# Two-layer trunk on eight cores: boundaries between couples joined to the steps, bonus sums in another bank, an addition moved to GpSimd, and a reordered second half of layer 2

## The chip, the cores and the metric

The kernel runs as one program on the 8 cores of one Trainium2 chip. Each core has five engines with a queue each: TensorE (PE, with its weight loads listed apart as PEld), VectorE (DVE), ScalarE (ACT), GpSimd (POOL) and SyncE (SP, which only starts transfers here). The engines are told what to wait for by semaphores; the program has a layer of named ticks over them: `x.wait_ge('dve', 'kt2', c, i)` waits until DVE has finished the instruction that was given the name `kt2` for couple `c`, index `i`. The metric is the device time of one execution in microseconds (us), on the slowest core; the kernel's time is the median over executions.

## The reference, cut to what matters

Two layers of a diffusion trunk, run on each core over 2048 tokens of 1024 channels: four cores hold a 2048-token request (two per request, one of them in turned order, each delivering half of the outputs), four hold 256-token requests. No core waits for another.

Layer 1 is a convolution mixer and a bidirectional RWKV-7 mixer side by side:

```
kk = heads(kf * k_k);  kk = kk / maximum(sqrt(sum(kk * kk, -1)), 1e-12)
k_mod = heads(kf * (1 + (iclr - 1) * k_a))          # iclr = sigmoid(low rank), one per direction
step: s_kk = s . kk ;  s = s * w - s_kk (kk * a) + v k_mod ;  o = s . r
o = unorient(o)                                      # sum of both directions
gn = (o - mean) * rsqrt(var + eps) * ln_w + ln_b     # group norm over 64 channels of a head
bonus = sum(r * k_mod * r_k, over direction and channel) * v
o_wkv = (gn + bonus) * silu(zw);  y = concat(o_conv, o_wkv) @ w_out
```

Then a gated residual, a second RMSNorm (scale and shift), and layer 2, gated linear attention in both directions with 4 heads of 128 x 256 state, an output norm, a gate, an output projection, a residual and a final RMSNorm.

## The kernel before, in words

**Stages.** Up to 393 us come the modulation, the first norm, the convolution mixer and its part of the output. Then RWKV in four *couples* (c = 0 to 3) of 256 channels, which are 4 heads or 2 pairs `p` of heads. Then the output projection with the second norm, and layer 2.

**A couple's boundary.** `pe_proj_krkk` projects k (two pairs by four token quarters `t4`, `kp`), then r (`rp`), each of these 16 *column groups* being 8 matmuls of 128x512 into one of the six banks `RB`. The norm of kk runs along with r, in eight tiles i (128 x 512): DVE scales k (`kt0`), ACT squares it (`kt1`), PE sums over a head by a block matrix (`kk`), DVE clamps (`kt2`), ACT takes ln and exp (`act_norm_kk`), POOL multiplies (`kkf`). `KTS` is the table of their buffers: two sets of three tiles, so tile i waits for tile i-2. Beside it runs the group norm of the couple before, in four quarters: POOL multiplies bonus sums with v into the one tile `BVG` (`bv`); ACT squares (`gsq`); DVE takes sums, mean and variance in `GST` (`dve_gn_a`, ends with `gc`); ACT takes the root (`grs`); POOL scales (`gsc`, 2.05 us in the rows below); DVE adds (`dve_gn_b`, ends with `xn`) into one of two `XNB`. POOL does `bv` and `gsc` of a quarter one after the other in `pool_gn`, after every second kk tile. Then `pe_end` transposes the result and projects the gate zw (8 column groups more), ACT applies the gate's function (`act_end`), DVE multiplies (`wy`, lines 1044 to 1049), and `pe_proj_v` computes v in eight groups of small matmuls, evacuated by ACT and DVE in turn (`v`, in `Vs`).

**The steps.** Blocks n of 256 columns go through: low-rank matmul (`pe_lora`, into bank `PJ`, which `claim` lets it take only when the evacuations of the block before are done), ACT's tanh for decay and gate (`act_gate`: `th`, `ta`), a scaled gate (`act_gg`), DVE's addition of 1 to the tanh and a scan (`dve_cum`), ACT's two exponentials (`act_exps`), POOL's operands (`pool_km`, `pool_opnd`: `ff`, `ko`, `ao`, `ro`), DVE's (`dve_b1`, `dve_b2`: `t1b`, `bo`, `pr`), and `pe_bonus`, eight matmuls of 64x1 that sum `pr` over the channels into four columns of `PJ`, from which `dve_bon` copies them into `BON`. Four blocks are a prologue; then 34 steps i = -2 to 31 per couple run for both directions and both pairs at once, in a software pipeline: block n = i+6, scores of chunk b = i+2 (`scb`, `sck`), levels of a triangular inverse for a = i+1 and b (`pe_level`, evacuated by ACT as `pp` and by DVE as `tk`), and the state step i (`z0`, `uu`, `ss`, outputs `oo` in bank `CH1`, columns 0 to 255). `Oa` collects the outputs: ACT copies those of i < 16 (`ob`), DVE adds those of i >= 16. In every step each engine's order is written out by hand: `pe_step`, `act_step`, `dve_step`, `pool_step`. Weights of the next couple are fetched by POOL's queue in steps 0 to 7 (`pool_wk`) and 28 (`pool_w2`).

**The second norm.** For each quarter `t4` the output projection (`pe_wo`) feeds `dve_x2` (residual), ACT's squares and PE's sums (`pe_ss1`); then x times 1/rms goes through two buffers `NTN`: POOL multiplies even channel tiles and DVE writes them to `HT`, DVE multiplies odd ones and ACT writes them.

**Layer 2.** Units of projections fill a two-part loop over 16 chunks (`UA` in the first, `UB` in the second part). For a chunk the state is scaled and copied to `SBG` by four ACT copies (`act_sb`, tick `gsb`, each with a factor per partition), `pe_kv` and `pe_o` use it, `dve_d` updates the state. Gates of later chunks (`pe_gate`, `act_ggate`, `act_es`, `dve_cs`, `pool_prep`) run ahead. In the second part the outputs of both directions are summed (`os`), squared, normalised (`grs`), multiplied with the gate (`yt`), transposed in two halves (`pe_gtr`, bank `TRB`) and evacuated (`act_yev`). In round i this last part is done for the chunk c+1 of the round before, and `pe_gtr` of the two halves stands between the units.

Nothing plans the order: it is the order in the program, engine by engine, and the waits written beside each instruction.

Of the kernel before, what the change touches and what calls it, by code (L numbers as in the profile page):

```python
# [118 lines left out]
def program(nc, ticks):  # L119
# [49 lines left out]
    GST = sb("GST", [128, 64])  # L169
# [51 lines left out]
    BVG = E[:, 7936:8960]  # L221
    XNB = [eb(a, 512).rearrange("p (k a v) -> p k a v", k=8, a=2) for a in (8960, 7168)]
# [34 lines left out]
    NTN = [ef(14080, 512), ef(14592, 512)]  # L257
# [332 lines left out]

    def pe_proj_krkk(pe, c):
        n = 0
        for p in range(2):
            pe.wait_ge('dma', 'wk', c, p)
            for t4 in range(4):
                pe_col(pe, RB[n % 6], WKS[p], t4, ('act', 'k', c, p, t4), 'kp', c, p, t4)
                n += 1
        for p in range(2):
            pe.wait_ge('dma', 'wk', c, 2 + p)
            for t4 in range(4):  # L600
                pe_col(pe, RB[n % 6], WKS[2 + p], t4, ('act', 'r', c, p, t4), 'rp', c, p, t4)
                n += 1
                i = 4 * p + t4
                pe.wait_ge('act', 'kt1', c, i)
                claim(pe, RB[n % 6], ('dve', 'kt2', c, i))
                mm(pe, PS[RB[n % 6]][:], BDm, KTS[i % 2][1], True, True).then_inc(*pe.tick('kk', c, i))
                n += 1

    KBANK = {}
    n_ = 0  # L610
    for p_ in range(2):
        for t_ in range(4):
            KBANK[('k', p_, t_)] = RB[n_ % 6]
            n_ += 1
    for p_ in range(2):
        for t_ in range(4):
            KBANK[('r', p_, t_)] = RB[n_ % 6]
            KBANK[('kk', p_, t_)] = RB[(n_ + 1) % 6]
            n_ += 2
# [120 lines left out]
    def pe_so(pe, c, i):  # L740
# [8 lines left out]
        claim(pe, CH1, ('act', 'ob', c, i) if i < 16 else ('dve', 'ob', c, i))  # L749
        for u, (z, p) in enumerate(UZ):  # L750
# [9 lines left out]
    def pe_step(pe, c, i):  # L760
# [4 lines left out]
        pe_bonus(pe, c, n - 1) if n <= 32 else None  # L765
# [5 lines left out]
        pe_so(pe, c, i) if C else None  # L771
        pe_bkt(pe, c, b) if B else None
# [5 lines left out]
    def pe_end(pe, c):  # L778

        for i in range(8):  # L780
# [6 lines left out]
            for q in range(8):  # L787
                for h in range(2):
                    m = mm(pe, PS[bank][hs(h), q * 64:(q + 1) * 64], XNB[t4 % 2][hs(h), q, p, :], IDB[hs(h), hs(h)], True, True)
            m.then_inc(*pe.tick('tr', c, i))  # L790

    def pe_wkv(pe):
# [50 lines left out]
    def act_kt1(act, c, i):  # L843
        act.wait_ge('dve', 'kt0', c, i)
        if i >= 2:
            act.wait_ge('pe', 'kk', c, i - 2)
        act.h.activation(out=KTS[i % 2][1], in_=KTS[i % 2][0], func=ACT.Square).then_inc(*act.tick('kt1', c, i))

# [6 lines left out]
    def act_norm_kk(act, c, i):  # L855
        t = KTS[i % 2][2]
# [3 lines left out]
        act.h.activation(out=t, in_=t, func=ACT.Exp, scale=-0.5).then_inc(*act.tick('kr', c, i))  # L860

# [6 lines left out]

    def act_gn_rs(act, c, t4):
        v = GST[:, 16:32]  # L870
        act.wait_ge('dve', 'gv', c, t4)
        act.h.activation(out=v, in_=v, func=ACT.Ln, bias=EPS[:, 1:2], scale=1.0).then_inc(*act.tick('gln', c, t4))
        act.wait_ge('act', 'gln', c, t4)
# [1257 lines left out]
```

## Time and profile before

| | |
|---|---|
| median of 3 executions | 2520.31 us (2519.47 to 2559.83) |
| profiled execution | 2509.64 us |
| its span, slowest core (core 2) | 2508.1 us |
| spans of the eight cores | 2493.9 to 2508.1 us |
| mean granted TensorE clock | 0.821 to 0.835 |
| busy, core 2: PE / PEld | 1784.1 (71%) / 1187.3 us (47%) |
| busy, core 2: DVE / ACT / POOL | 1464.6 (58%) / 1238.1 (49%) / 988.2 us (39%) |

The page and the trace are of one execution on core 2. A line number of a profile row is that of the helper that issues the instruction (`L273` is `mm`, every matmul; `L287` is `tt`, two-input products and sums; `L284` is `ts1`, tensor with one scalar; `L277` and `L278` are the copies of ACT; `L290` is `stt`), so rows are told apart by tiles and shapes: `E` and `G` are large shared buffers, `T` the tiles `T512`, `ps` the PSUM banks, `CF` the constants with the block matrix (its f32 matmul leaves two records), `VEC` the per-channel vectors, `FT` the factors of a chunk's end. "issue" is time in which the engine waited for nothing the profile shows.

### The profile page before, as it was taken

Reading aid. Unit: us, or ns where it says so; the run is one execution under the profiler, and the core shown is the slowest. Engines: PE = TensorE matmul, PEld = TensorE weight load, DVE = VectorE, ACT = ScalarE, POOL = GpSimd, SP = SyncE. Lnnn points to the kernel's source line nnn. Section 1 sums busy time; section 2 is a strip of 40 time slices with the busy share of each in tenths; the row PEclk is TensorE's granted clock in tenths of the full one; section 3 lists DMA queues with packets and bytes.
Section 4 is the critical chain, followed back from the end, with each engine's and each line's share of the span. In section 5 each row is a group of like instructions: output and inputs, shape, how many; then the busy total and the mean of one; then the engine's idle time right before and its main releaser. Section 6 shows DMA issues by size and latency. Waiting matters only on the chain.

```text
span 2508.1 us, 88103 instructions; the slowest of 8 cores (2493.9 to 2508.1 us)
## 1 busy us (share of the span) xinstructions
PE 1784.1 (71%) x35222; PEld 1187.3 (47%) x35304; DVE 1464.6 (58%) x3023; ACT 1238.1 (49%) x2554; POOL 988.2 (39%) x1383
## 2 busy tenths in 40 slices
PE   1599998577777557677665677756777768598656
PEld 0244443366664246566344566624666643244322
DVE  1576542377773557776346677544677765447445
ACT  2422212467664346665335676433666633457653
POOL 0433321466551346554226665223555531313200
PEclk9899999778787867877786787777678779799877
DMA  9265442010000002000000100000000035301402
GB/s 263 84 151 134 73 119 78 2 30 9 8 8 8 4 7 37 6 8 13 3 5 13 31 8 8 12 0 5 6 15 8 8 70 191 67 23 29 126 18 76
DMA packets 40834, 110.61 MB, mean 44 GB/s; under 512 B 4304, under 2 KB 10960, under 8 KB 37232
## 3 DMA queue, kind: packets, MB, share of 16 engines
q1 hardware_dynamic: 28288, 73.90, 9.0%
q0 software_dynamic: 12144, 31.07, 7.5%
q8 instruction: 286, 4.69, 0.8%
q14 instruction: 116, 0.95, 0.1%
HBM read 110.85 MB, written 25.17 MB: 54 GB/s over the span
## 4 chain that ended last, share of the span: by engine, by line
PE 49%; issue 13%; ACT 12%; DVE 12%; POOL 10%; DMA 2%; DVEq 0%; ACTq 0%; SPq 0%; POOLq 0%
PE ps L273 49%; POOL E L287 6%; ACT E L277 5%; DVE E L287 3%; DVE E L290 2%; DMA E<-ada 2%; POOL G L287 2%; DVE G L287 1%; DVE T L1577 1%; ACT E L919 1%; POOL T L287 1%; ACT E L920 1%; POOL FT L287 1%; DVE HT L281 1%; DVE T L284 0%
## 5 line engine op out<-in xcount | busy, mean ns | idle before, releaser
L273 PE MATMUL ps<-E 64*64 64x64 bf16 (+1 forms) x22592 | 754.1, 219 | 282.0 <-ACT E L277 110.3
L273 PEld LDWEIGHTS ps<-E 64*64 64x64 bf16 x22592 | 661.0, 129 | 372.0 <-issue 363.8
L277 ACT ACTIVATE E<-ps 128x512 bf16<-128x512 f32 (+2 forms) x1088 | 534.8, 520 | 470.2 <-PE ps L273 457.1
L287 POOL TENSOR_TENSOR E<-G,E 128x256 f32<-128x256 bf16 (+2 forms) x288 | 257.5, 894 | 461.6 <-ACT E L908 306.0
L287 DVE TENSOR_TENSOR E<-ps,E 128x256 bf16<-128x256 f32 (+1 forms) x704 | 302.9, 443 | 138.3 <-PE ps L273 125.6
L287 DVE TENSOR_TENSOR E<-ps,CB 128x512 bf16<-128x512 f32 (+1 forms) x400 | 229.3, 600 | 175.5 <-PE ps L273 174.6
L273 PE MATMUL ps<-G,E 64*64 64x64 bf16 (+1 forms) x3544 | 293.9, 229 | 35.9 <-DVE BON L1112 13.5
L273 PE MATMUL ps<-HT,E 128*128 128x512 bf16 x1189 | 270.1, 385 | 34.8 <-ACT E L277 12.2
L273 PEld LDWEIGHTS ps<-G,E 64*64 64x64 bf16 (+1 forms) x3544 | 203.6, 126 | 65.6 <-issue 53.5
L273 PE MATMUL ps<-HT,G 128*128 128x512 bf16 x803 | 212.7, 416 | 20.6 <-ACT E L880 17.6
L273 PEld LDWEIGHTS ps<-HT,E 128*128 128x128 bf16 x1216 | 119.4, 99 | 180.4 <-issue 45.4
L273 PEld LDWEIGHTS ps<-HT,G 128*128 128x128 bf16 x832 | 85.3, 106 | 141.8 <-issue 70.1
L287 POOL TENSOR_TENSOR E<-E,FT 128x256 f32<-128x256 f32 x128 | 108.8, 850 | 65.6 <-DVE E L287 61.1
L290 DVE SCALAR_TENSOR_TENSOR E<-E 128x256 bf16<-128x256 f32 x128 | 56.8, 443 | 121.4 <-ACT E L920 120.4
L277 ACT ACTIVATE G<-ps 128x512 bf16<-128x512 f32 (+1 forms) x138 | 68.9, 500 | 113.0 <-PE ps L273 112.2
L287 POOL TENSOR_TENSOR E<-E,ID 128x256 bf16<-128x256 bf16 x128 | 85.5, 668 | 94.2 <-DVE E L287 42.2
L273 PE MATMUL ps<-OB,E 128*128 128x512 bf16 x501 | 112.4, 383 | 5.5 <-DVE G L290 4.9
L287 POOL TENSOR_TENSOR FT<-E,MSK 128x4 f32<-128x4 f32 x128 | 54.4, 425 | 151.5 <-ACT E L920 150.9
L273 PE MATMUL ps<-IDB,E 64*64 64x64 bf16 (+1 forms) x2656 | 89.7, 207 | 29.5 <-DVE E L287 15.9
L1065 DVE TENSOR_TENSOR_SCAN E<-CB,E 128x256 f32<-128x256 bf16 x128 | 94.8, 741 | 13.6 <-DVE E L284 0.5
L287 POOL TENSOR_TENSOR E<-E 128x256 bf16<-128x256 f32 x128 | 101.8, 796 | 0.0
L273 PE MATMUL ps<-ONEB,E 64*64 64x1 bf16 x1024 | 44.6, 183 | 75.8 <-DVE E L290 75.5
(172 smaller groups left out, 2642.3 us busy)
## 6 DMA issues: line engine op xcount, KB each, us to landing
E<-ada SPq DMA_DIRECT2D x48, 512.0 KB, 6.1
x<-G SPq DMA_DIRECT2D x48, 256.0 KB, 2.2
G<-xT SPq DMA_DIRECT2D x8, 1024.0 KB, 21.3
E<-ewt POOLq DMA_DIRECT2D x32, 256.0 KB, 8.9
G<-ewt POOLq DMA_DIRECT2D x32, 256.0 KB, 4.1
G<-x SPq DMA_DIRECT2D x8, 1024.0 KB, 10.7
E<-ewout POOLq DMA_DIRECT2D x2, 2048.0 KB, 17.3
o_wkv<-E SPq DMA_DIRECT2D x32, 128.0 KB, 1.7
```

The costliest lines, as they stand in the source:

```text
L273: return pe.h.matmul(out, lhsT, rhs, start=start, stop=stop)
L277: return act.h.activation(out=out, in_=in_, func=ACT.Copy)
L281: return e.h.tensor_scalar(out=out, in0=a, scalar1=s1, scalar2=s2, op0=op0, op1=op1)
L287: return e.h.tensor_tensor(out=out, in0=a, in1=b, op=op)
L290: return e.h.scalar_tensor_tensor(out=out, in0=a, scalar=s, in1=b, op0=op0, op1=op1)
L919: act.h.activation(out=EN[0][:, :, 1:65], in_=cs, func=ACT.Exp, scale=-HLAM).then_inc(*act.tick('en', c, n))
L920: act.h.activation(out=EN[1][:, :, 1:65], in_=cs, func=ACT.Exp, scale=HLAM).then_inc(*act.tick('ep', c, n))
L1065: dve.h.tensor_tensor_scan(out=CSU, data0=CB[:, B_RS:B_RS + 256], data1=TH, initial=0.0, op0=ALU.mult, op1=ALU.add).then_inc(*dve.tick('cs ...
L1577: dve.h.tensor_tensor_scan(out=Ta[:], data0=CB[:, B_RST:B_RST + 512], data1=Tb[:], initial=0.0, op0=ALU.mult, op1=ALU.add).then_inc(*dve.t ...
```

## The change

1. **KTS** has six pairs of tiles instead of two sets of three; `kt2` and the norm are written over the square's tile. kt0 of tile i waits for POOL's product of tile i-6.
2. **Boundary orders.** `KRO` lists the 24 units of k, kk and r: kk tiles begin after four groups of k, with the banks in that order. v is projected before `pe_end`, so the gate and `wy` come last. `GST`, `BVG` are double, `XNB` has four tiles. `pool_gn` is split into `pool_bv` and `pool_gsc`, and the orders of ACT, DVE and POOL are rewritten. v's evacuations wait for the `bv` of their own quarter.
3. **Last boundary.** All of the group norm first, then all gates and `wy`.
4. **Steps.** The bonus sums go to columns 256 to 259 of bank `CH1`, their matmuls after the outputs, DVE's copy after `b2`; the copies and additions of the outputs wait for the bonus matmuls, the outputs for the bonus copy. The addition of 1 to tanh (`sig`) is done by POOL at the head of `pool_km`.
5. **Second norm.** Eight `NTN` buffers; DVE multiplies tiles 1, 2, 4, 5, 7 (ACT writes them), POOL 0, 3, 6 (DVE writes them).
6. **Layer 2.** The state copies are one POOL product of 128 x 1024 (`pool_sb`), whose factor is a broadcast over columns. In the second part a chunk's normalisation, transposes and evacuations are done in its own round; the second half of a transpose goes to the gate's bank `GBK` for c >= 2.

```diff
-    KTS = [[T512[0][:], T512[1][:], T512[2][:]], [E[:, 4096 + 512 * k:4608 + 512 * k] for k in range(3)]]
+    KTS = [(T512[2 * k][:], T512[2 * k + 1][:]) for k in range(2)] + [(ef(a, 512), ef(a + 512, 512)) for a in (2048, 3072, 4096, 5120)]
+    KRO = [('k', 0, 0), ('k', 0, 1), ('k', 0, 2), ('k', 0, 3), ('kk', 0, 0), ('k', 1, 0), ('kk', 0, 1), ('k', 1, 1), ('kk', 0, 2), ('k', 1, 2),
+           ('kk', 0, 3), ('k', 1, 3), ('kk', 1, 0), ('r', 0, 0), ('kk', 1, 1), ('r', 0, 1), ('kk', 1, 2), ('r', 0, 2), ('kk', 1, 3), ('r', 0, 3)] + [('r', 1, t) for t in range(4)]
     def pe_bonus(pe, c, n):
-        claim(pe, PJ, ('dve', 'bon', c, n))
+        if n or c:
+            pe.wait_ge('dve', 'bon', *((c, n - 1) if n else (c - 1, 31)))
...
-                m = mm(pe, PS[PJ][hs(h), q:q + 1], PRB[hs(h), q * 64:(q + 1) * 64], ONEB[hs(h), 0:1], True, True)
+                m = mm(pe, PS[CH1][hs(h), 256 + q:257 + q], PRB[hs(h), q * 64:(q + 1) * 64], ONEB[hs(h), 0:1], True, True)
     (pe_step)
-        pe_bonus(pe, c, n - 1) if n <= 32 else None
         pe_level(pe, c, a, 2) if A else None
...
         pe_so(pe, c, i) if C else None
+        pe_bonus(pe, c, n - 1) if n <= 32 else None
     (pe_wkv)
             pe_proj_krkk(pe, c)
+            pe_proj_v(pe, c)
             pe_end(pe, c - 1) if c else None
-            pe_proj_v(pe, c)
     (dve_cum)
-        dve.wait_ge('act', 'th', c, n)
-        ts1(dve, TH, TH, 1.0, ALU.add).then_inc(*dve.tick('sig', c, n))
-        dve.wait_ge('dve', 'sig', c, n)
+        dve.wait_ge('pool', 'sig', c, n)
     (dve_wkv)
+            ga(0)
+            for i in range(3):
+                dve_kt0(dve, c, i)
+            gb_(0)
+            for i in range(3, 8):
+                dve_kt0(dve, c, i)
+                dve_kt2(dve, c, i - 4) if i >= 4 else None
+                ga(1) if i == 5 else None
+            gb_(1)
+            dve_kt2(dve, c, 4)
+            dve_kt2(dve, c, 5)
+            ga(2)
+            dve_kt2(dve, c, 6)
+            dve_kt2(dve, c, 7)
+            gb_(2)
+            ga(3)
+            gb_(3)
             dve_v(dve, c)
+            for i in range(8) if c else ():
+                dve_wy(dve, c - 1, i)
     def pool_km(pool, c, n):
         z, p, blk, bs = blk_of(n)
+        pool.wait_ge('act', 'th', c, n)
+        ts1(pool, TH, TH, 1.0, ALU.add).then_inc(*pool.tick('sig', c, n))
         pool.wait_ge('act', 'gg', c, n)
     (pool_wkv)
+            bv(0)
+            gsc(0)
+            bv(1)
             for i in range(8):
                 pool_kkf(pool, c, i)
-                if c and i % 2 == 1:
-                    pool_gn(pool, c - 1, i // 2)
+                gsc(1) if i == 2 else None
+                bv(2) if i == 4 else None
+                gsc(2) if i == 5 else None
+            bv(3)
+            gsc(3)
-    NTN = [ef(14080, 512), ef(14592, 512)]
+    NTN = [T512[k][:] for k in range(4)] + [ef(8192 + 512 * k, 512) for k in range(4)]
+    NDA, NPD = (1, 2, 4, 5, 7), (0, 3, 6)
     (pool_sb, for act_sb)
-        for h in range(4):
-            if z or c:
-                act.wait_ge('dve', 'gd', z, c + (1 if z else -1), h)
-            acopy(act, SBG[m % 2][:, hv(h)], DG[z][:, hv(h)], fidx(z, c, h)).then_inc(*act.tick('gsb', z, c, h))
+        h4 = lambda ap: ap.rearrange("p (h v) -> p h v", h=4)
+        tt(pool, h4(SBG[m % 2]), h4(DG[z]), bass.AP(FT, 36 + 4 * c if z else 4 * c, [[132, 128], [1, 4], [0, 256]]), ALU.mult).then_inc(*pool.tick('gsb', z, c))
     (pe_prog, second part)
-            pe_gate(pe, 20 + i) if i < 4 else None
             pe_kv(pe, 1, c)
+            pe_gate(pe, 20 + i) if i < 4 else None
+            pe_o(pe, 1, c)
             for u in UB[i][0:2]:
                 pe_unit(pe, u)
-            pe_o(pe, 1, c)
-            pe_gtr(pe, c + 1, 0) if i else None
+            pe_ta(pe, 20 + i) if i < 4 else None
             for u in UB[i][2:4]:
                 pe_unit(pe, u)
-            pe_gtr(pe, c + 1, 1) if i else None
-            pe_ta(pe, 20 + i) if i < 4 else None
+            pe_gtr(pe, c, 0)
+            pe_gtr(pe, c, 1)
     (pool_prog)
+        pool_sb(pool, 0, 0)
         for i in range(8):
...
+            pool_sb(pool, 0, i + 1) if i < 7 else None
+            pool_gout(pool, i) if i % 2 else None
             pool_prep(pool, n)
-            pool_gout(pool, i) if i % 2 else None
```

## Rows read from the trace of the kernel before

**Rows 1.** Page, part 4: the chain that ended last, shares by engine.

```profile
PE 49%; issue 13%; ACT 12%; DVE 12%; POOL 10%; DMA 2%; DVEq 0%; ACTq 0%; SPq 0%; POOLq 0%
```

**Rows 2.** Busy by stretch: us, busy (x) PE PEld DVE ACT POOL, clock, DMA share, GB/s.

```profile
406.40:456.10 49.70, 37.66 (x211) 16.86 (x214) 9.56 (x17) 24.04 (x41) 10.91 (x14) 1.00 0.08 11
507.00:776.60 269.60, 196.62 (x6931) 171.84 (x6928) 192.27 (x482) 172.61 (x393) 150.50 (x229) 0.77 0.07 14
776.60:887.00 110.40, 77.15 (x843) 40.22 (x850) 46.58 (x61) 38.38 (x66) 26.24 (x18) 0.84 0.01 4
792.50:849.50 57.00, 28.30 (x81) 10.44 (x80) 26.70 (x34) 23.04 (x40) 19.30 (x12) 0.76 0.00 0
872.50:887.20 14.70, 14.69 (x514) 14.32 (x512) 3.05 (x5) 2.72 (x5) 0.00 (x0) 1.00 0.02 5
2046.30:2092.00 45.70, 25.28 (x189) 10.40 (x194) 32.16 (x40) 15.35 (x24) 18.28 (x16) 0.73 0.72 173
```

**Rows 3.** Chain of waits, boundary of couple 1: start us, us, what.

```profile
812.31 1.24 DVE G L287
...
828.66 2.05 POOL G L287
830.80 1.24 DVE G L287
```

**Rows 4.** Chain of waits, couple 0's boundary: one column group.

```profile
405.96 1.73 PE ps L273 x8
```

**Rows 5.** Groups of PE by form, 776.6 to 887: busy, mean ns, idle before, releaser.

```profile
L273 PE MATMUL ps<-E,CF 128*128 128x512 f32 x8 | 4.3, 620 | 3.3 <-ACT E L847 3.3
```

**Rows 6.** Instructions on VEC, 776 to 887: ns min/median/max, first and last start, form.

```profile
L290 DVE SCALAR_TENSOR_TENSOR OB<-ps,VEC,E x8: 743/746/751, 859.2 to 872.9; 128x512 bf16<-128x512 f32 x8
...
L284 DVE TENSOR_SCALAR E<-G,VEC x4: 488/2034/2036, 783.0 to 845.4; 128x512 f32<-128x512 bf16 x4
```

**Rows 7.** Groups by form, whole span.

```profile
L287 POOL TENSOR_TENSOR E<-E,ID 128x256 bf16<-128x256 bf16 x128 | 85.5, 668 | 94.2 <-DVE E L287 42.2 <-DVE BON L287 29.8 <-DVE BON L1112 21.8
...
L284 DVE TENSOR_SCALAR E<-E 128x256 f32<-128x256 f32 x128 | 38.7, 302 | 2.5 <-ACT E L895 1.9 <-ACT E L899 0.6
...
L1297 POOL COPY E<-E 128x128 f32<-128x128 f32 x32 | 10.4, 326 | 0.0
```

**Rows 8.** Waits, 530 to 770 us: idle engine, released by; us, times, longest.

```profile
POOL E L287 <- ACT E L908: 47.2, 24, 2.6
...
PE ps L273 <- DVE E L290: 7.4, 12, 2.2
```

**Rows 9.** Timeline of a step, 935 to 944 us: start, us, what.

```profile
935.38 0.38 PE L273 MATMUL ps<-ONEB,E 64*64 64x1 bf16 x8
...
936.42 0.15 DVE L1112 COPY BON<-ps 128x4 f32<-128x4 f32 x1
```

**Rows 10.** Busy by stretch, a prologue.

```profile
887.00:926.00 39.00, 12.70 (x293) 9.49 (x293) 21.90 (x45) 17.93 (x39) 20.48 (x32) 0.56 0.01 1
```

**Rows 11.** Chain of waits, the last quarter of the second norm.

```profile
2178.48 1.27 POOL E L287
...
2185.30 1.59 POOL E L287
...
2187.45 0.69 DVE E L287
...
2188.22 0.82 ACT HT L1393
```

**Rows 12.** Busy by stretch, layer 2: first half, then two parts of the second.

```profile
2253.00:2303.00 50.00, 43.06 (x244) 21.82 (x248) 36.52 (x60) 39.85 (x80) 16.75 (x24) 0.97 0.17 41
2352.90:2425.50 72.60, 32.20 (x169) 16.86 (x171) 31.78 (x57) 42.36 (x79) 10.37 (x12) 0.74 0.19 56
2425.50:2478.00 52.50, 37.12 (x187) 18.60 (x186) 31.27 (x61) 27.48 (x53) 0.00 (x0) 0.83 0.05 21
```

**Rows 13.** Groups of ACT by form, 2341.3 to 2478.

```profile
L278 ACT ACTIVATE G<-E,FT 128x256 bf16<-128x256 f32 x32 | 13.5, 493 | 1.4 <-DVE E L290 1.4
```

More of the change, by code:

```diff
@@ L844, in act_kt1 @@
         act.wait_ge('dve', 'kt0', c, i)
-        if i >= 2:
-            act.wait_ge('pe', 'kk', c, i - 2)
-        act.h.activation(out=KTS[i % 2][1], in_=KTS[i % 2][0], func=ACT.Square).then_inc(*act.tick('kt1', c, i))
+        act.h.activation(out=KTS[i % 6][1], in_=KTS[i % 6][0], func=ACT.Square).then_inc(*act.tick('kt1', c, i))
     def act_copy_r(act, c, i):
@@ L1013, in dve_gn_a @@
     def dve_gn_a(dve, c, t4):
         o = Oa[:, 8 * t4:8 * t4 + 8].rearrange("p k a v -> p (k a) v")
-        if t4:
-            dve.wait_ge('pool', 'gsc', c, t4 - 1)
+        m, v, q = [GST[:, GOF(t4) + 16 * k:GOF(t4) + 16 * k + 16] for k in range(3)]
+        if t4 >= 2:
+            dve.wait_ge('pool', 'gsc', c, t4 - 2)
         else:
             dve.wait_ge('dve', 'ob', c, 31)
-            dve.wait_ge('pool', 'gsc', c - 1, 3) if c else None
-        dve.h.tensor_reduce(out=GST[:, 0:16], in_=o, axis=AX.X, op=ALU.add).then_inc(*dve.tick('g0', c, t4))
+            dve.wait_ge('pool', 'gsc', c - 1, t4 + 2) if c else None
@@ L1214, in dve_wkv @@
             dve_gn_a(dve, 3, t4)
-            if t4 < 2:
-                dve_gn_b(dve, 3, t4)
-            else:
-                dve_wy(dve, 3, 2 * t4 - 4)
-                dve_wy(dve, 3, 2 * t4 - 3)
-                dve_gn_b(dve, 3, t4)
-        for i in range(4, 8):
+            dve_gn_b(dve, 3, t4 - 1) if t4 else None
+        dve_gn_b(dve, 3, 3)
+        for i in range(8):
             dve_wy(dve, 3, i)
@@ L1390, in act_norm1 @@
         act.h.activation(out=r, in_=r, func=ACT.Exp, scale=-0.5).then_inc(*act.tick('rstd1', t4))
-        for c in range(1, 8, 2):
+        for c in NDA:
             act.wait_ge('dve', 'nt1', t4, c)
-            act.h.activation(out=HT[:, c, tsl[t4]], in_=NTN[1], func=ACT.Identity, bias=MOD[:, 1, c:c + 1], scale=G1[:, 1, c:c + 1]).then_inc(*act.tick('nh1', t4, c))
+            act.h.activation(out=HT[:, c, tsl[t4]], in_=NTN[c], func=ACT.Identity, bias=MOD[:, 1, c:c + 1], scale=G1[:, 1, c:c + 1]).then_inc(*act.tick('nh1', t4, c))
     def dve_x2(dve, t4):
@@ L1531, in act_ggate @@
         act.wait_ge('pool', 'ngb')
+        wait_x_read(act)
         if n >= 2:
@@ L1946, in dve_prog @@
             dve_k(dve, 20 + i) if i < 4 else None
+            ou = [u for u in UB[i] if u[0] == 'o']
+            for u in ou[:1]:
+                dve_x3(dve, u)
+            dve_yt(dve, c)
             dve_att(dve, 20 + i) if i < 4 else None
-            for u in UB[i]:
-                dve_x3(dve, u) if u[0] == 'o' else None
-        dve_yt(dve, 0)
+            for u in ou[1:]:
+                dve_x3(dve, u)
         for ft in range(8):
@@ L1985, in pool_prog @@
         pool.h.dma_start(out=ow(0, 4096), in_=d_owout).then_inc(*pool.landing('wout', 'owo'))
-        for i in range(4):
-            pool_prep(pool, 20 + i)
+        pool_sb(pool, 1, 7)
+        for i in range(7):
+            pool_prep(pool, 20 + i) if i < 4 else None
+            pool_sb(pool, 1, 6 - i)
     with st:
```

254 lines of the change are left out of this document (119 added, 135 removed).

## The prediction

> **What bounds the kernel now.** I read the page's chain first: TensorE (PE) holds 49% of it, and 13% is time in which nothing visible holds an engine back [rows 1]. So no engine is the bound throughout, and the stretches have to be read one by one. In the busy table one pass of 32 steps (there are four, 270 to 278 us) has PE at work for 196.6 of 269.6 us, with DVE at 192 and ACT at 173: close to balanced, PE slightly ahead, and the granted clock is 0.77, a mix of the two levels 1.2 and 2.4 GHz [rows 2]. The stretch from a pass's last output matmul to the next pass's first low-rank matmul is another thing: 110.4 us with PE busy for 77.2, DVE 46.6, ACT 38.4 and GpSimd (POOL) 26.2 [rows 2]. It comes three times (110.4, 109.5, 110.3). Over half of it, 57.0 us, is the r projection with the norm of kk, where PE works for 28.3 us [rows 2]. There the chain of waits is a ring: DVE finishes a quarter of the group norm at 812.3, two kk tiles follow, POOL's group-norm product comes at 828.7, and DVE is back at the same line at 830.8. The ring of 18.5 us (two kk tiles and a quarter of the group norm) is run three times and once in part [rows 3]. Its cause is in the code: two kk buffer sets and one set of group-norm sums, so each tile waits for the tile two before it, through all four engines. This is latency, and the change rebuilds just this.
>
> **Part 1, the three couple boundaries.** Removed: the waits of `kt0`, `kt1` and `kt2` on the tile two back (six sets instead of two), the single sums, BVG and XNB buffers, and the order in which kk begins only when all of k is projected. No arithmetic goes. The floor is PE's own work: 16 column groups at 1.73 us [rows 4] are 27.7; 8 kk matmuls (two records each) at 4.3/4 = 1.08 [rows 5] are 8.6; v is 14.7 [rows 2]; the gate needs 8 more column groups, 13.8, and some 3.7 for its transposes (my estimate, 128 small matmuls at the rate of v's 514). That is 68.5 instead of 110.4: a gain of 42 at most. The other limit is DVE: 46.6 busy, of which the eight `wy` writes, 6.0 [rows 6], now come after everything, leaves 41; I add four stops of 2 us for POOL's products [rows 3], so its v copies come at about 49. PE can run six v groups ahead of them (six banks), so two groups (3.6) and the gate (17.5) follow, with about 4 us of cold start and hand-over: 74, a gain of 36. I take 35 each, 105 in all. The lower end is 20 each, if each quarter of the group norm still holds the next back.
>
> Here the trace holds something against the change. A DVE `kt0` of 512 columns takes 0.488 us or 2.034 us [rows 6]; the long ones ran beside one of POOL's two-input products. The new order has POOL run bv, gsc, bv right beside the first kt0s. From the row, all eight blocked would be 8 x 1.55 = 12.4 us per boundary against 6.2 now. I count two more blocked ones as inside my 35. The Trainium skill ("SBUF — State Buffer", Who interferes with whom) says that VectorE in a two-port mode and GpSimd take one port pair by an exclusive lock for the whole instruction, and names tensor_scalar among the operations that can. By that rule the gain would be smaller whenever POOL starts first; it is rival B.
>
> **Part 2, couple 0's boundary.** The same without group norm: 49.7 us now [rows 2] against 27.7 + 8.6 and 1.5 of tail, 38: -11 (-5 to -14).
>
> **Part 3, the prologues.** Tanh + 1 moves to POOL, whose queue is in order: block n's addition now stands behind block n-1's operands, and DVE's scan waits for it, with DVE's T1B, BO and PR queued behind the scan. In a prologue (39 us, POOL busy 20.5 [rows 10]) nothing else hides that. An addition of 256 columns on POOL lies between its copy of 128 columns, 0.33, and its two-input form of 256, 0.67 [rows 7]; I take 0.45, nearer the copy as it has one input. At worst four blocks each pay it and a hand-over of 0.8, +5; the scaled gate already waits for POOL there, so I take +2 each, +8 in all.
>
> **Part 4, the 128 steps.** In 240 us of a pass POOL waits 47.2 us (24 waits) for the scaled gate, which comes behind tanh [rows 8], so the addition lies in idle time; if that cover went it would cost 0.45 x 128 = 58. DVE loses 0.302 us per step [rows 7]; DVE runs late in about half the steps, so I count -0.15. Moving the bonus sums off the low-rank bank removes PE's waits for DVE's product, 7.4 us in the same stretch [rows 8], -0.23 per step, and the low-rank matmul no longer waits for the bonus copy. Against it: the eight small matmuls, which fill 0.38 us where PE was waiting anyway [rows 9], now stand between the outputs and the transposes; behind running work I take 0.11 (ends 0 and 0.38). And DVE's 0.15 us bonus copy [rows 9] now stands ahead of the last two inverse evacuations, which PE waits for: +0.15. Sum -0.12, times 128: **-15**. All good terms alone give -0.53 (-68), all bad ones +0.53 (+68).
>
> **Part 5, the last boundary.** 45.7 us [rows 2] with the double sums but all writes behind all norms: the last three bank reuses wait for the first write, so most is given back: -3 (0 to -6).
>
> **Part 6, the second norm.** From the first POOL product at 2178.48 to the end of the last ScalarE write at 2189.04 is a ping-pong of 10.6 us through one buffer per engine, POOL at 1.59, DVE 0.69, ACT 0.82 [rows 11]. It comes four times; for the middle quarters PE finds a bank late as well, since x2 is queued behind it on DVE. With eight buffers a quarter is DVE's five products and three writes, at most 8 x 0.69 = 5.5, then one ACT write: 6.3. So the last quarter is 4.3 shorter, and the same saving in quarters 1 to 3 comes out of the DVE and ACT queues ahead of the last one. About 16 of 17 us reach the end: -16 (-10 to -18). Its transfers start earlier, which hurts nobody.
>
> **Part 7, layer 2.** First half: ACT's state copies go to POOL. ACT is busy for 39.9 and PE for 43.1 of 50.0 us [rows 12], so at most 7 can come off. But POOL's copy of 1024 columns (2.05 by its nearest product [rows 3]) and, in odd rounds, the output product now stand ahead of the preparations that DVE's keys and PE's transposes wait for: 0 taken (-5 to +7). Second half: 72.6 + 52.5 us with PE busy for 69.3 [rows 12], latency again. The 32 copies at 0.493 us (13.5 us [rows 13]) stood in the ring between the gate's exponentials and the squares; they go to an idle POOL. Finishing a chunk in its own round keeps DVE from mixing two chunks, but PE now waits for it, and the next gate for its bank. I take -16 (-8 to -24).
>
> **Sum.** -105 - 11 + 8 - 15 - 3 - 16 + 0 - 16 = -158. The profiled execution took 2509.6 (span 2508.1 and 1.5 around it), so 2352; the median of the runs stands 10.7 above it: **2362 us**.
>
> **Rivals.** A (forecast, 0.60): 2362, own range 2325 to 2400.
> B (0.13), the shared port: kt0 and the small means are blocked at nearly every meeting. Blocked kt0s cost 6 more per boundary, four means up to 1.55 each another 6, both in the ring that sets DVE's end, 12 x 3, and some of the kt0s of the first boundary: 2362 + 40 = 2402. For it: half of the kt0s of the boundaries are long already [rows 6]. Against: with six sets a late kt0 has slack.
> C (0.12), the steps pay: the bonus matmuls cost their whole 0.38 and DVE's copy 0.15 in the cycle, while the removed wait only moves to the next inverse evacuation. +0.15 net per step is +19, against my -15: 2396.
> D (0.08), another order becomes the bound: the four quarters of the group norm still go one behind the other, 15 less per boundary, and layer 2 only gives 8: 2415.
> E (0.04), slower than before: POOL's queue sets the steps. If tanh + 1 meets DVE's two-operand work and takes 2.03 like the blocked kt0, the scan, the exponentials and POOL's own operands all come 1.6 later, and the scores wait for those. That is 1.6 x 128 = +205, 2567. It decides from 1.25 per step on. Against it are 119 us of idle POOL per pass: 150.5 busy of 269.6 [rows 2].
> F (0.03), the boundaries show no gain since the ring is set by something unseen: 2467.
>
> The range 2300 to 2430 holds A to D and the better half of the steps' bounds. About 2% is what a measurement of this kernel can tell from no change; A to D are faster than that, F lies at its edge, E is slower: 0.93, 0.04, 0.03.
>
> **What would show it.** Right: from the last output matmul to the first low-rank matmul 70 to 80 us, three times, PE clock there above 0.84; no 18.5 us ring; in the passes no wait of the low-rank matmul for BON; 265 to 274 us per pass; the four blocks of second norm some 16 us shorter; POOL additions at about 0.45. Wrong: passes over 280 us (C, E), kt0 at 2 us in most places (B), PE waiting for DVE in v (D). The step I trust least is part 4, where small terms of both signs are multiplied by 128.

## The result, and the profile after

The changed kernel takes 2437.33 us (median of 4, 2433.77 to 2440.22) against 2520.16 us: a ratio of 0.967, interval 0.965 to 0.969, 83 us faster. The forecast was 2362, its range 2300 to 2430. The direction held; the gain was about half of what I forecast.

I read the same named instructions in each core's trace and took the median of the eight cores per stretch (a pass runs from the first state product to the last output matmul, a boundary from there to the next low-rank matmul). "Before" is the mean of two profiled executions, the one shown ahead and that of run e9_before.

| stretch | forecast | before | after | moved |
|---|---|---|---|---|
| couple 0's boundary | -11 | 76.2 | 62.2 | -14.0 |
| four prologues | +8 | 153.1 | 171.9 | +18.9 |
| three inner boundaries | -105 | 330.4 | 246.3 | -84.1 |
| four passes (means) | -15 | 1090.3 | 1099.4 | +9.1 |
| last boundary | -3 | 45.7 | 47.3 | +1.6 |
| output projection, second norm | -16 | 96.9 | 85.7 | -11.2 |
| layer 2, first half | 0 | 88.1 | 98.5 | +10.4 |
| layer 2, second half | -16 | 126.9 | 118.0 | -8.9 |
| everything else | 0 | | | +1.2 |

In the profiles of e2_bon, e8_sb1 and e13_late one or two of the eight cores took 15 to 50 us longer at a lower granted clock, so their times are not compared, only the medians per stretch. The rows add up to -77; the rest of the 83 is that the profiled executions before were faster than that kernel's median.

Busy time by stretch of the changed kernel, core 2 (columns as in rows 2): a pass, an inner boundary, a prologue, the last boundary, the halves of layer 2.

```profile
501.70:775.80 274.10, 193.69 (x6933) 168.99 (x6929) 186.97 (x457) 173.64 (x394) 164.68 (x255) 0.79 0.07 14
775.80:857.70 81.90, 71.69 (x850) 39.73 (x849) 48.95 (x60) 37.45 (x66) 28.72 (x18) 0.95 0.02 6
857.70:901.20 43.50, 13.83 (x304) 10.61 (x306) 19.48 (x41) 18.90 (x41) 24.97 (x40) 0.56 0.00 1
1981.30:2029.50 48.20, 25.84 (x194) 10.45 (x194) 38.28 (x40) 12.87 (x22) 21.55 (x16) 0.63 0.78 202
2178.90:2277.40 98.50, 82.10 (x455) 40.77 (x455) 63.57 (x110) 51.85 (x95) 52.39 (x45) 0.95 0.14 34
2277.40:2395.40 118.00, 68.38 (x360) 35.16 (x361) 57.45 (x107) 59.06 (x101) 27.92 (x24) 0.78 0.24 67
```

Against the boundary of [rows 2], PE now works for 71.7 of 81.9 us instead of 77.2 of 110.4, at a granted clock of 0.95 instead of 0.84: the ring of [rows 3] is gone. VectorE in the last boundary is busy for 38.3 us where it was 32.2, with 40 instructions in both: some of them got longer.

The addition on GpSimd, of the groups by form:

```profile
L284 POOL TENSOR_SCALAR E<-E 128x256 f32<-128x256 f32 x128 | 108.6, 848 | 128.5 <-ACT E L888 127.9
```

It takes 0.85 us, nearly twice the 0.45 that I took between the rows of [rows 7]. The page of the kernel before had a row of the same type and width, GpSimd's two-input f32 product, which I did not use:

```profile
L287 POOL TENSOR_TENSOR E<-E,FT 128x256 f32<-128x256 f32 x128 | 108.8, 850 | 65.6 <-DVE E L287 61.1
```

### The profile page after: what moved, and what is told of

Its sections match the earlier page's. It is cut to its first block, busy times and chain, and to the rows that moved or that the text cites. A ratio compares the mean times of both kernels' runs of the same rounds, so it can differ in the third digit from the quotient of the medians.

```text
span 2434.7 us, 87843 instructions; the slowest of 8 cores (2423.6 to 2434.7 us)
## 1 busy us (share of the span) xinstructions
PE 1770.5 (73%) x35304; PEld 1184.6 (49%) x35304; DVE 1450.8 (60%) x2895; ACT 1217.4 (50%) x2492; POOL 1098.2 (45%) x1523
## 4 chain that ended last, share of the span: by engine, by line
PE 51%; issue 13%; ACT 13%; DVE 11%; POOL 8%; DMA 3%; ACTq 0%; DVEq 0%; SPq 0%; POOLq 0%
PE ps L273 51%; ACT E L277 5%; POOL E L287 5%; DVE E L287 3%; DMA E<-ada 3%; DVE E L290 2%; DVE G L287 1%; DVE T L1599 1%; ACT E L912 1%; ACT E L913 1%; POOL G L287 1%; POOL T L287 1%; POOL FT L287 1%; POOL E L284 1%; DVE HT L281 1%
## 5 line engine op out<-in xcount | busy, mean ns | idle before, releaser
L277 ACT ACTIVATE E<-ps 128x512 bf16<-128x512 f32 (+2 forms) x1088 | 540.9, 520 | 481.4 <-PE ps L273 466.7
L273 PE MATMUL ps<-G,E 64*64 64x64 bf16 (+1 forms) x3544 | 299.7, 230 | 13.9 <-issue 5.9
L287 POOL TENSOR_TENSOR E<-G,E 128x256 f32<-128x256 bf16 (+2 forms) x276 | 206.4, 748 | 166.4 <-ACT E L901 83.9
L273 PE MATMUL ps<-HT,G 128*128 128x512 bf16 x832 | 206.7, 401 | 6.1 <-ACT E L873 5.1
L284 POOL TENSOR_SCALAR E<-E 128x256 f32<-128x256 f32 x128 | 108.6, 848 | 128.5 <-ACT E L888 127.9
L273 PEld LDWEIGHTS ps<-HT,G 128*128 128x128 bf16 x832 | 81.9, 102 | 119.9 <-issue 44.1
L273 PEld LDWEIGHTS ps<-IDB,E 64*64 64x64 bf16 (+1 forms) x2656 | 72.1, 122 | 95.2 <-issue 93.7
```

The costliest lines, as they stand in the source:

```text
L273: return pe.h.matmul(out, lhsT, rhs, start=start, stop=stop)
L277: return act.h.activation(out=out, in_=in_, func=ACT.Copy)
L284: return e.h.tensor_scalar(out=out, in0=a, scalar1=s1, scalar2=None, op0=op0)
L287: return e.h.tensor_tensor(out=out, in0=a, in1=b, op=op)
```

## Prologues and steps: the addition and the bonus sums

The chain of waits of the changed kernel in a prologue (start us, us, what):

```profile
873.53 0.65 POOL E L287
874.18 0.82 POOL E L284
875.26 0.85 issue
876.28 0.34 ACT E L888
876.72 0.48 ACT E L892
877.34 0.60 ACT E L901
878.24 0.32 ACT E L913
878.70 0.44 POOL FT L287
879.14 0.92 POOL E L287 x2
880.12 0.46 issue
880.58 0.64 POOL E L287
881.22 0.82 POOL E L284
```

A ring of 7.0 us per block: GpSimd's last operand of a block, then its addition for the next block (in order behind it), VectorE's scan (the 0.85 us shown as "issue"), ScalarE's two tanhs and scaled gate for the block after (L888, L892, L901), its exponentials (L913), and GpSimd's operands again.

**e1_sig**: the addition back on VectorE.

```diff
     (dve_cum)
-        dve.wait_ge('pool', 'sig', c, n)
+        dve.wait_ge('act', 'th', c, n)
+        ts1(dve, TH, TH, 1.0, ALU.add).then_inc(*dve.tick('sig', c, n))
+        dve.wait_ge('dve', 'sig', c, n)
     (pool_km: its wait for th and its ts1 taken out)
```

> The changed kernel with the addition of 1 to tanh back on VectorE (all else as changed). Theory 1 (the addition costs 0.85 us on GpSimd instead of the 0.45 I took, and stands ahead of GpSimd's operands): the four prologues go back from 43 to 39 us each (-17), and the passes give 2 to 4 us each (-12): about 2408 in all. Rival (the addition lies in idle time in the steps, as I predicted): only the prologues move, passes stay at 273 to 281: 2420. Second rival (VectorE is tight in the steps and its 0.30 us count there): passes get longer by 0.15 x 32 = 5 each, which takes the prologues' gain away: 2438.

Measured: prologues 36.6, 37.9, 37.5, 37.7, so 22 us shorter in all; passes 275.3 (mean over cores and passes; changed kernel 274.8). Median 2421.3 us, ratio to before 0.959 [0.953, 0.965]; the first rival had 2420. The addition cost 5.5 us per prologue and nothing that shows in a step.

**e2_bon**: the bonus sums back in the low-rank bank, at their old places.

```diff
-                m = mm(pe, PS[CH1][hs(h), 256 + q:257 + q], ...
+                m = mm(pe, PS[PJ][hs(h), q:q + 1], ...
     (pe_bonus again ahead of level 2, dve_bon ahead of tk 2, claim(pe, PJ, ...), the waits on bon taken out)
```

> The changed kernel with the bonus sums back in the low-rank bank and at their old places in the orders of TensorE and VectorE. Theory 1 (the new place is worth the wait of the low-rank matmul that it removes, 0.23 us per step, and nearly nothing else): passes 7 us longer each, 2465. Rival (the removed wait only moves to the next inverse level, and the new place costs what it saves): passes within 1 us, 2437. Second rival (the eight matmuls behind the outputs cost their whole 0.38 us): passes shorter by 5 each, 2417.

Measured: passes 273.8, prologues 45.2, 45.9, 45.9, 45.6: **2.7 us longer each**. None of the three theories named that: the new bank is worth 11 us in the prologues and nothing visible in the steps (1 us per pass the other way, no more than these passes vary from kernel to kernel).

**e5_both**: both undone, e1_sig and e2_bon together.

> The changed kernel with both step edits undone: the addition back on VectorE, the bonus sums back in the low-rank bank. The runs e1_sig and e2_bon left the passes at 274 to 276 us where the kernel before had 271.6 (mean over eight cores and four passes). Theory 1 (each edit alone costs nothing in a step, but either one leaves TensorE a less favourable order; both undone give the old step): passes 271 to 272, prologues 39. Rival (the passes are longer for another reason, as buffers placed elsewhere, the waits left over or a clock that pays for the denser boundaries): passes stay at 274 to 276, prologues 39 to 40.

Measured: prologues 37.7, 38.8, 39.0, 38.7, so with the addition on VectorE the new bank is worth only 1.1 us each (e1_sig); passes 275.4. **e9_before** is the kernel before, once more:

> The kernel before itself, profiled once more. With both step edits undone (e5_both) the passes stayed at 275.4 us, where the first profile of the kernel before has 271.6. Theory 1 (that profiled execution, 2509.6 us where the kernel's other executions are at 2520, was a favourable one in its passes, and neither edit costs or saves anything in a step): this one has passes of 274 to 275 us and boundaries of 110, prologues of 38, a second norm of 97, first and second half of layer 2 of 88 and 127. Rival (the changed kernel's passes are really 3 us longer each, from placement or clock): again 271 to 272.

Measured: passes 273.6, boundaries 110.1, 110.3, 110.2, prologues 37.4 to 39.1, norm 96.8, layer 2 88.1 and 126.8; so the first profile of before, with 271.6 and a granted clock of 0.776 in its passes (0.766 here), was a favourable one. Nine kernels with both step edits have passes of 273.7 to 275.9 us (mean 274.8), the five with one or none of them 273.7 to 275.4 (mean 274.7). The step edits are worth 0 within about 1 us per pass. Against the two profiles of before some 2 us per pass remain, and some 1.6 of them when passes of equal granted clock are compared over all cores; neither edit makes them, and what does is open. Over four passes that is the +9 of the table.

Why the removed wait gave nothing shows in PE's waits between 530 and 770 us of the changed kernel (columns as in rows 8):

```profile
PE ps L273 <- ACT E L277: 25.9, 55, 0.7
PE ps L273 <- issue: 18.5, 19, 1.8
PE ps L273 <- POOL E L287: 13.1, 6, 2.5
PE ps L273 <- DVE E L287: 9.2, 19, 0.8
```

The 7.4 us for VectorE's product of [rows 8] are gone from the list, and these four waits hold 66.7 us, where PE's whole list between 530 and 770 us came to 63.8 before. The wait moved to other evacuations, as rival C had it. Run e2_bon shows the exchange the other way: with the bonus sums back in their old bank the wait for VectorE's product is there again (6.7 us), the one for ScalarE's evacuations falls from 25.9 to 23.3, that for VectorE's other products from 9.2 to 4.5, and the passes stay.

## Inner boundaries: ScalarE's stop, and products that meet

Waits of VectorE and TensorE in couple 1's boundary, 1177 to 1240 us, changed kernel:

```profile
DVE G L287 <- POOL G L287: 9.5, 3, 3.8
DVE E L284 <- ACT G L277: 2.8, 2, 2.4
DVE GST L1024 <- ACT E L867: 2.5, 1, 2.5
...
PE ps L273 <- DVE E L284: 5.6, 2, 3.5
PE ps L273 <- ACT OB L277: 3.8, 1, 3.8
```

The 3.8 us for ScalarE's r copy come from this (timeline; idle time before in brackets):

```profile
1229.40 0.31 ACT L858 ACTIVATE GST<-GST,EPS 128x16 f32<-128x16 f32 x1 [6.41 <-DVE GST L290]
1229.80 0.22 ACT L860 ACTIVATE GST<-GST 128x16 f32<-128x16 f32 x1
1230.16 1.58 ACT L277 ACTIVATE OB<-ps 128x512 bf16<-128x512 f32 x3
1230.65 1.90 POOL L287 TENSOR_TENSOR G<-G,GST 128x1024 f32<-128x1024 f32 x1 [2.48 <-DVE G L287]
1230.91 5.30 PE L273 MATMUL ps<-G,HT 128*64 128x128 bf16 x125 [3.78 <-ACT OB L277]
```

ScalarE waits 6.4 us for the last quarter's variance with three r copies behind it, and v's fourth group waits for a bank.

**e4_grs**: that root after the r copies.

```diff
                 if i == 4:
                     gsq(3)
-                    grs(3)
                 gsq(2) if i == 1 else grs(2) if i == 2 else None
+            grs(3)
```

> The changed kernel with one edit in ScalarE's boundary order: the root of the last group-norm quarter (grs 3) after all r copies instead of ahead of r copies 5 to 7. Theory 1 (ScalarE's queue stops 6.4 us there with three r copies behind it, so TensorE has no bank for v's fourth group for 6.7 us): v's groups 3 to 6 go 6 us earlier, the last one is held by VectorE's copy; each of the three boundaries is 4 us shorter: 2425. Rival (VectorE's queue, which ends the group norm 58 us after the pass, sets the v copies anyway): under 1 us each, 2436.

Measured: 78.8, 78.8, 78.9 instead of 82.0, 82.4, 81.9; median 2429.4 us, ratio 0.959 [0.954, 0.964]. Theory 1, with some 3.2 us instead of 4.

The group norm's weight product, 1.22 us in all four quarters before, in the changed kernel (instructions on LNS: ns min/median/max), and one meeting in the timeline:

```profile
L287 DVE TENSOR_TENSOR G<-G,LNS x4: 1225/2208/2919, 1187.6 to 1232.7; 128x1024 f32<-128x1024 f32 x4
...
1185.93 1.74 DVE L284 TENSOR_SCALAR E<-G,VEC 128x512 f32<-128x512 bf16 x1 [2.44 <-ACT G L277]
1187.58 2.92 DVE L287 TENSOR_TENSOR G<-G,LNS 128x1024 f32<-128x1024 f32 x1
```

**e11_nobv**: GpSimd's `bv` cut to one column of 64 and VectorE's addition reading the norm weights; the bonus is left out.

> The changed kernel with GpSimd's product of bonus sums and v (bv, 1.9 us, 128x1024) cut to its first column of 64, in all boundaries, and VectorE's last addition of the group norm reading the norm weights in its place: the bonus is left out of the output. VectorE's instructions are the same in number and size. Theory 1 (a VectorE instruction that meets a large GpSimd product is held up): VectorE's kt0 of 1.7 and 1.5 us beside bv go to 0.48, its 1.22-us products beside bv to 1.22, and the boundaries get 2 to 4 us shorter, the last one 4 to 6. Rival (the long durations come from VectorE's own operands or from TensorE's and ScalarE's traffic): they stay, and boundaries move by less than 1 us.

Measured: 79.2, 80.1, 80.3 (-2.2 on average), last boundary 43.9 (-3.4). The LNS product fell only to 1720 median and two kt0s stayed at 1.5 and 1.7: they meet `gsc` and the kk products, which are still there. VectorE's waits for `gsc` stay at 9.5 us, so the shorter queue of GpSimd is not what helped. What did fall accounts for the gain. In an inner boundary the first LNS product went from 2.92 to 1.24 us, and one of the small scalings of the means (`GST`, 128x16) from 0.62 to 0.17: 2.1 us. In the last boundary VectorE's large products kept their durations, but two of the four small scalings, 1.94 and 1.75 us beside `bv` in the changed kernel, took 0.26 and 0.17: 3.3 us. The four of the last boundary, the changed kernel first, then e11_nobv:

```profile
L284 DVE TENSOR_SCALAR GST<-GST 128x16 f32<-128x16 f32 x4 | 4.0, 999 | 0.0
L284 DVE TENSOR_SCALAR GST<-GST 128x16 f32<-128x16 f32 x4 | 0.7, 185 | 0.0
```

So `bv` alone holds 2 us of an inner boundary and 3 of the last, by the VectorE instructions that it meets. These small scalings are the "small means" of rival B; the kernel before had one of them at 1.92 us in the last boundary and none in the inner ones.

**e7_gsc**: the scaling `gsc` on VectorE, as its first operation in `dve_gn_b`; GpSimd's taken out.

> The changed kernel with the scaling of the group norm (gsc) on VectorE instead of GpSimd, in all four boundaries; GpSimd keeps bv and the kk products. Theory 1 (VectorE waits 9.5 us per boundary for that product, and its own products beside it take 2.2 to 2.9 instead of 1.22 us): although VectorE gets 4 x 1.22 more, the boundaries go from 82.2 to about 76, the last one from 47.2 to about 44. Rival (VectorE's queue is the bound of the boundary by its own work): each boundary 3 to 5 us longer.

Measured: 80.4, 80.8, 80.2, last 48.6. Inner boundaries 1.6 shorter instead of 6, the last 1.3 longer: neither theory. The 9.5 us of waits for GpSimd are gone, but 4.9 us of work came in and VectorE's products still take 2.1 to 2.7 beside `bv` and the kk products.

## Second norm and last boundary

**e6_norm**: all eight products of a quarter on VectorE, same buffers, same writers.

```diff
-            tt(pool, NTN[c], X[:, c, tsl[t4]], RSTD[t4 % 2], ALU.mult)...   (c = 0, 3, 6)
+        for c in (1, 2, 0, -1, 4, 5, 3, -4, 7, 6, -7):                      (negative: the write of that tile)
```

> The changed kernel with all eight products of a quarter of the second norm on VectorE and none on GpSimd (the same eight buffers, ScalarE and VectorE write the same tiles as in the changed kernel). Theory 1 (a VectorE product that runs beside a GpSimd product takes 1.75 instead of 0.69 us, and GpSimd's takes as long): all products at 0.69, a quarter takes 8 x 0.69 + 3 x 0.5 = 7.0 and a last write, 7.3 us from the root instead of 8.1, in spite of three more products in the queue; the stretch of output projection and norm goes from 85.7 to 82 or 83. Rival (the long products come from the buffers or from TensorE's traffic): products stay at 1.7 where they were, a quarter takes 10 us, the stretch 90 or more.

Measured: 82.0 instead of 85.7. VectorE's products by form, first the changed kernel, then e6_norm (busy, mean ns):

```profile
L287 DVE TENSOR_TENSOR E<-G,E 128x512 f32<-128x512 f32 x12 | 12.1, 1035 | 0.0
L287 DVE TENSOR_TENSOR T<-G,E 128x512 f32<-128x512 f32 x8 | 9.5, 1224 | 15.6 <-ACT E L1408 15.6
```

```profile
L287 DVE TENSOR_TENSOR T<-G,E 128x512 f32<-128x512 f32 x16 | 10.3, 686 | 15.2 <-ACT E L1407 15.2
L287 DVE TENSOR_TENSOR E<-G,E 128x512 f32<-128x512 f32 x16 | 10.3, 684 | 0.0
```

Twenty products took 21.6 us with GpSimd at work; thirty-two take 20.6 without it. A meeting in the changed kernel's timeline, two products on each engine:

```profile
2092.74 2.36 DVE L287 TENSOR_TENSOR T<-G,E 128x512 f32<-128x512 f32 x2 [2.53 <-ACT E L1408]
2092.85 3.37 POOL L287 TENSOR_TENSOR T<-G,E 128x512 f32<-128x512 f32 x2 [10.23 <-ACT E L1408]
```

VectorE's first was almost alone (0.69), its second took 1.7, and so did each of GpSimd's. The second engine gained nothing. VectorE's writes got longer as well: the eight from `T` take 1.01 us on average in the changed kernel and 0.55 in e6_norm. In the ping-pong of [rows 11] the two engines mostly took turns, but the rows had a sign of it. GpSimd's product took 1.27 us alone and 1.59 each time VectorE's was still running, as the timeline of the kernel before shows:

```profile
2178.48 1.26 POOL L287 TENSOR_TENSOR E<-G,E 128x512 f32<-128x512 f32 x1 [7.31 <-ACT E L1390]
2180.31 0.68 DVE L287 TENSOR_TENSOR E<-G,E 128x512 f32<-128x512 f32 x1
2180.55 1.57 POOL L287 TENSOR_TENSOR E<-G,E 128x512 f32<-128x512 f32 x1 [0.80 <-DVE HT L281]
```

The Trainium skill ("SBUF — State Buffer", Who interferes with whom) says that a VectorE instruction with two SBUF inputs contends with a GpSimd instruction that reads SBUF, and that tensor_reduce never does on trn2. The traces agree with both: products 0.69 alone and 1.7 beside GpSimd's, the group norm's reductions 1.20 to 1.22 in all 32 cases of each kernel, those beside GpSimd's work too. I had drawn on this section for tensor_scalar alone and had priced no product by it.

For the last boundary see e13_late below.

## Layer 2

**e3_l2**: first half as before (four ScalarE copies, GpSimd's old order), second half as changed.

> The changed kernel with the first half of layer 2 as before (four ScalarE copies per chunk, GpSimd's old order); the second half keeps the single GpSimd product and its new order. Theory 1 (the product of 2.6 us and, in odd rounds, the output product stand ahead of the gate preparation that VectorE's keys and TensorE's transposes wait for): the eight rounds go from 98.5 back to 88 us, all of it reaches the end: 2427. Rival (ScalarE was also relieved, and the longer first half comes from another start of the gates): 2437, no change. In either case the second half stays at about 157 us from its first round to the end.

Measured: first half 87.9, second 117.0, as theory 1; the profiled execution took 2430.0 us, that of the changed kernel 2436.3.

**e8_sb1**: as e3_l2, and ScalarE's copies in the second half too, its new order kept.

> As e3_l2 (first half of layer 2 as before), and the state copies of the second half back on ScalarE as well, four per chunk; the new order of the second half stays. It tells which of the two edits of the second half gave its 9 us. Theory 1 (the reordering, a chunk finished in its own round): the second half stays near 117 to 119 us. Rival (taking 13.5 us of copies off ScalarE): back to 125 or more. In both cases the first half is 88.

Measured: first half 87.8, second half 127.1. The rival: all 9 us come from the copies.

**e12_ord**: GpSimd's output product behind the preparation again.

> The changed kernel with one edit in the first half of layer 2: GpSimd's output product (gout, odd rounds) behind the gate preparation again, as in the kernel before; the single state product stays ahead of it. Theory 1 (GpSimd's queue: in odd rounds gout and the state product, 2.4 + 2.6 us, stand ahead of the preparation that ScalarE's exponentials and VectorE's keys wait for): the odd rounds go from 14 back to 12 us, the first half from 98.5 to about 91. Rival (the state product alone, with its wait for VectorE's last state update, is what delays the preparation): 96 to 98.

Measured: 97.9, so my theory fell; the rival's.

**e13_late**: in the first half the preparation ahead of the state product; in the last boundary the old order of VectorE and ScalarE.

```diff
-            pool_sb(pool, 0, i + 1) if i < 7 else None
-            pool_gout(pool, i) if i % 2 else None
             pool_prep(pool, n)
+            pool_sb(pool, 0, i + 1) if i < 7 else None
+            pool_gout(pool, i) if i % 2 else None
```

> The changed kernel with two edits in separate stretches. First, in the first half of layer 2, GpSimd does a round's first gate preparation ahead of the state product (and the output product stays behind both). Theory 1 (the state product, which waits for VectorE's last state update, stands ahead of the preparation, and ScalarE, VectorE and TensorE wait for that): the first half goes from 98.5 to 88 to 90. Rival (GpSimd's product of 2.6 us is itself late for TensorE's outputs, against ScalarE's four copies one by one): 95 or more. Second, the last boundary has the old order of VectorE and ScalarE (each quarter of the group norm ends before the next begins, the first writes between them) with the new buffers. Theory 1 (in the new order VectorE's last addition of a quarter always meets GpSimd's scaling and takes 2.7 instead of 1.22 us): 47.3 goes to about 45. Rival (the new order is not what costs): 47 or more.

Measured: first half 91.9, last boundary 50.1. Of the 10.4 us, 6.6 are the place of the state product and the output product in GpSimd's queue, 0.6 of it the output product's by e12_ord. GpSimd's group in the changed kernel's first half, then in e13_late's:

```profile
L287 POOL TENSOR_TENSOR G<-E,FT 128x1024 bf16<-128x1024 f32 x8 | 20.1, 2517 | 30.7 <-PE ps L273 20.9 <-DVE E L290 9.8
```

```profile
L287 POOL TENSOR_TENSOR G<-E,FT 128x1024 bf16<-128x1024 f32 x8 | 17.8, 2231 | 0.0
```

GpSimd stood for 30.7 us at the head of this product, waiting for the outputs and the state, with gate preparations behind it. What the other 3.8 us are was not separated; in the first four rounds a second gate preparation still stood behind the state product. Taking the copies off ScalarE gave the first half nothing that shows: 91.9 against 88.1 before. The last boundary got worse with the old order of VectorE and ScalarE, so that order is not its loss. In that run `bv` follows each scaling at once, as the second `BVG` buffer allows, and meets VectorE's weight product, which takes 2.1 to 2.8 us in three of four quarters; in the changed kernel it is the addition that meets `gsc`:

```profile
L287 DVE TENSOR_TENSOR E<-G,E 128x1024 bf16<-128x1024 f32 x4 | 9.4, 2357 | 0.4
L287 DVE TENSOR_TENSOR G<-G,GST 128x1024 f32<-128x1024 f32 x4 | 4.9, 1218 | 0.0
L287 DVE TENSOR_TENSOR G<-G,LNS 128x1024 f32<-128x1024 f32 x4 | 4.9, 1216 | 0.0
```

Before, the same addition took 1.22. Three meetings at 1.5 us are 4.5, and the second small scaling, 1.75 us where it was 0.17 before, makes 6.1, the whole growth of VectorE's busy time from 32.2 to 38.3 us. That this is more than the overlap had to give fits the +1.6 us; no run took both meetings out.

## All of it together

**e10_best**: e1_sig, e4_grs, e6_norm, the first half of layer 2 as in e3_l2, and e7_gsc in the inner boundaries.

> The changed kernel with what the runs so far showed to be better: the addition on VectorE (e1_sig, -22), the last root after the r copies (e4_grs, -9), the first half of layer 2 as before (e3_l2, -10), the second norm's products on VectorE (e6_norm, -3.7), and the scaling of the group norm on VectorE in the three inner boundaries (e7_gsc, -1.7 each). Theory 1 (they lie in separate stretches and add up): 2437 - 50 = 2387. Rival (with ScalarE's stop gone, VectorE's own queue holds v's copies, so its added work costs): boundaries at 79 or more instead of 77.5, 2392.

Measured: **2377.6 us** (2373.3 to 2380.4), ratio 0.945 [0.943, 0.946]: 60 faster than the changed kernel. Boundaries 76.4 three times, prologues 36.5 to 37.7, norm 82.0, layer 2 87.8 and 116.4, passes 273.7. The parts add up and 10 us more came: the boundaries gained 5.7 us each where the two edits had given 3.2 and 1.6 alone, and the passes are 1.1 us shorter each, which no edit explains.

**e14_ub**: e10_best with the old order of layer 2's second half (GpSimd's product kept) and of the last boundary.

> As e10_best, with the second half of layer 2 in its old order (a chunk's normalisation and transposes in the round after, all in one bank) but the state copies still one GpSimd product, and the last boundary in the old order as in e13_late. Run e8_sb1 showed that the new order without the product gives nothing (127.1 us against 126.9 before). Theory 1 (the product gives its 9 us in either order): second half 117 to 119, in all 2377 - 2 for the last boundary = 2375. Rival (product and order only work together): second half 124 or more, 2384.

Measured: second half 118.0, last boundary 49.8; three of four executions took 2386.6 to 2392.9 us (the fourth 2443.6), some 14 more than e10_best and not 2 fewer, ratio 0.945 [0.937, 0.953]. The last boundary gave 2.3 of them instead of saving 2, the second half 1.6, and the passes, untouched by the edit, 1.7 each (275.4). The product gives its 9 us in either order. The reordering is worth 0 to 2, which can't be told from 0: kernels with the same second half have 115.8 to 118.6.

## Why the prediction was wrong

- **Part 1, three boundaries** (-105, came to -84). The ring did go, and the floor stood: with e10's repairs they take 76.4, against 74 in my sum. Two terms were mis-sized. I gave VectorE 49 us to its v copies and it took 58: it waited 15.5 us instead of four times 2, and its products beside GpSimd's took up to 2.9 us. The kt0s that I had weighed were the lesser part: two of eight were long. I had also misread them in [rows 6]: before, three of eight were long, 4.6 us per boundary, not half and 6.2. And I did not look at what stood behind `grs(3)` on ScalarE, 3.2 us per boundary.
- **Part 2** (-11, -14): held.
- **Part 3, prologues** (+8, +19). The mechanism was right, the size was not: 0.85 instead of 0.45 us, and a ring through GpSimd's operands at each of the blocks: +5.5 each instead of +2. The nearest row by type was GpSimd's f32 product of 256 columns, 0.85 on the page; I had taken two rows of other types. The bonus bank gave some of it back, which I had not counted.
- **Part 4, steps** (-15, +9). With 24 us the largest single miss. The -0.23 of the removed wait and the -0.15 of VectorE's relief were the terms that failed: the wait moved to other evacuations, and the two edits together are worth 0. The cover of the addition held, as forecast. The +9 that is left lies in neither edit and its cause is open. Rival C, which said that the wait moves, still took off the 0.23; without it, its +0.15 per step is +0.38.
- **Part 5** (-3, +1.6) **and part 6** (-16, -11): the same miss twice. I counted both engines at the durations they have when they take turns, though the change makes them run together (part 5 without `bv`, in e11_nobv, took 43.9 us, 1.8 less than before; the rest of its cause is read from durations). In part 6 a quarter took 8.1 us from the root, not 6.3.
- **Part 7.** First half (0, +10.4): I named the order in GpSimd's queue and let it cancel against ScalarE's relief, although ScalarE's relief gave nothing there. Second half (-16, -9): the copies gave 9, the order that I counted on gave nothing.
- **The range.** Rivals B (shared port), C (the wait moves) and D (the group norm's order, layer 2) were priced one at a time. They lie in different stretches and all three came true in part, so their losses added up: 77 us gained over the stretches instead of 158. Each alone was inside 2430, the sum was not.

## What to carry to other kernels

When a change makes two engines work at the same time that took turns before, take no duration from the old trace for either: look for rows where they already met, and where VectorE and GpSimd both ran products with two operands in SBUF here, the second engine gave no gain. Before putting a waiting instruction into an in-order queue, list what stands behind it; here `grs(3)` (3.2 us per boundary), the addition (5.5 us per prologue) and the state product (6 us of layer 2) were short or idle-time work for their own engine, and the cost came from what waited behind them. Rivals in separate stretches are not alternatives: for the low and the high end, add their prices.

## What the runs showed of the hardware

A VectorE product of 128x512 f32 took 0.69 us alone and 1.7 beside a GpSimd product, which itself took 1.7 where 1.27 was its shortest [rows 11]; at 128x1024 it was 1.22 alone and 2.1 to 2.9 there. A VectorE scaling of only 128x16 took 0.17 us alone and 1.75 to 1.94 beside GpSimd's 1.9-us product of 128x1024, and ended within 0.1 us of that product's end: there the meeting cost what was left of the other engine's instruction. GpSimd's addition of a constant to 256 f32 columns takes 0.85 us, as long as its two-input product (0.82). And an execution's passes differ by 2 us with the granted clock: 271.6 at 0.776 and 273.6 at 0.766 for the same kernel, so a profile's own stretch must be set against a second profile before 1% of it is explained.
